# Streaming a small moving operand once instead of eleven times, and turning an eviction's walk round

## The chip, the cores and the metric

The kernel runs on one core of one Trainium2 chip. The metric is device time in microseconds (us) of one execution. The core has five engines that run their own instruction streams and meet at semaphores: PE (TensorE: matrix multiplication into PSUM), PEld (the same engine's weight loads, which overlap its matmuls), DVE (VectorE), ACT (ScalarE), POOL (GpSimd) and SP, which here only issues DMAs. In a matmul one operand is stationary (it is loaded into the array as weights, here nearly always 128 x 128) and the other is moving (its columns stream through the array); the moving operand's columns are the output's columns.

## What is computed

One layer of an encoder over 512 prompt tokens and 8 sequences of 16 new tokens (with 512 cached positions each), so 640 tokens of width 1024, in fp32. Cut to the parts that matter here:

```
ada = silu(c) @ w_ada + b_ada                      # 9 conditioning vectors c: 1 prompt + 8 samples; 1024 -> 6144
sh1, sc1, gt1, sh2, sc2, gt2 = split(ada)
h = rmsnorm(x, g_mix_pre) * (1 + sc1) + sh1
sb_q, sb_k, sb_v, q_lat, ckv, krope = split(h @ w_in)
sb_o  = stick_breaking_attention(sb_q, sb_k, sb_v)          # 8 heads x 64
mla_o = latent_attention(q_lat, ckv, krope)                 # 8 heads
merged = concat(rmsnorm(sb_o), rmsnorm(mla_o))
x = x + gt1 * rmsnorm(merged @ w_out)
h2 = rmsnorm(x, g_ffn_pre) * (1 + sc2) + sh2
# PEER: 8 heads pick their 16 best of 128 x 128 experts by two keys (i1, i2)
idx, gate = top16(...)                             # per token: 128 pairs of keys with a gate each
act = gelu(h2 @ u_experts.T) * gate                # only at the chosen experts
x = x + gt2 * rmsnorm(act @ v_experts)
```

## The kernel before

The program is a row of eight phases, each with its own semaphores and a barrier of all engines behind it: condition_and_project, latents, prompt_attention, sample_attention, merge, keys, gates, experts. Within a phase the order on each engine is the order in which its block is written; nothing else schedules it.

**Small moving operands.** Four places multiply a full 128 x 128 weight tile by an operand that has few columns of its own, and repeat these columns by a broadcast read until they are about 96. `WIDE = 96` and `COPIES = WIDE // NC_ + 1` = 11 set that, with `NC_` = 9 conditioning vectors.

- The conditioning of the first phase (L383): 16 output tiles of `ada` with 8 matmuls each, weights `wada` as they arrive by DMA (eight loads of 1 MB), moving operand `cT[:, k, :]`, 9 columns, streamed 11 times = 99 columns. Each output tile writes 99 PSUM columns, of which the first 9 are kept; the next tile overwrites the rest. VectorE's `adaT` (L477) waits for the last of them, and with it the rest of the phase: the modulated input `hT`, its split into `hin` and the split of the input weights `win`.
- The conditioning of prompt_attention (L936): the other 32 output tiles, two in each of 16 rounds. A round is one block of 128 queries and one pair of heads; in PE's order a round is: transposes of the softmax weights (L915 on `pr`), the next round's latent scores (L903, L905), values (L927 on `pT`), the next round's stick-breaking scores (L894), the conditioning (L936, 16 matmuls), transposes of the stick-breaking weights (L915 on `t`), values (L927 on `aT`).
- The scores of the 16 new keys in sample_attention (L1249, L1256, L1257): the 16 key columns are repeated to 96.
- The sums of squares in merge (L1478): 40 matmuls of squared outputs by a column of ones, repeated to 96, ahead of the output projection (L1494).

An fp32 matmul shows in the trace as two MATMUL records, each with a weight load of its own: the 16 matmuls of a round are 32 records.

**The gates phase.** For 384 of the tokens a dense table of gates is made, `gates[token block][key 2][key 1][token]`, in DRAM. A group is G = 4 tokens, and there are 96 groups. For a group VectorE writes the one-hot rows `first` (L1858, L1862) and `second` (L1863), ScalarE scales three rows of `first` by the tokens' gates (`weigh`, L1899, three instructions; the fourth row is scaled on VectorE), PE multiplies `second` by `first` for each token (L1879), and ScalarE copies the result, 4 tokens x 128 keys in one PSUM bank, into `stage` (L1906). `stage` is [128 partitions, 128 keys, 64 tokens]; when its 64 tokens are full SP stores its 4 MB to DRAM (L1843), and there are two of it. PSUM holds a token's 128 keys side by side; `stage` holds a key's 64 tokens side by side, so the eviction transposes key and token:

```
act.activation(stage[e][:, :, bass.ds(at, G)].rearrange("p i n -> p n i"),
               PS[:, g, :].rearrange("p (n i) -> p n i", n=G), ACT.Copy)
```

It walks a token's 128 keys inside: it reads PSUM element after element and writes each element 64 elements (256 bytes) behind the last. On ScalarE `weigh` of the next group stands ahead of the eviction of this one. Buffers `first`, `second` and PSUM banks are four deep. The experts phase reads the table back (`gt`, from `gates`), after the last store.

Of the kernel before, what the change touches and what calls it, by code (L numbers as in the profile page):

```python
# [65 lines left out]
NC_ = 1 + NSEQ  # L66


WIDE = 96
COPIES = WIDE // NC_ + 1  # L70


HI, LO = 0, 1
# [110 lines left out]
def phase_condition_and_project(nc, A, env):  # L184
# [54 lines left out]
    with nc.Block() as block:  # L239
# [130 lines left out]
        def _(pe):  # L370
# [7 lines left out]
            for i in range(NWA):  # L378
                pe.wait_ge(wada_in[i], 16)
                for j in range(WA):  # L380
                    m = i * WA + j
                    for k in range(KD):
                        mm = pe.matmul(PS[:, 2, m * NC_:(m + COPIES) * NC_], wada[i][:, k, j * P:(j + 1) * P],  # L383
                                       cT[:, k, :].unsqueeze(1).broadcast_to((P, COPIES, NC_)), start=k == 0, stop=k == KD - 1)
            mm.then_inc(ada_psum, 1)
# [407 lines left out]
def phase_prompt_attention(nc, A, env):  # L793
# [29 lines left out]
    with nc.Block() as block:  # L823
# [64 lines left out]
        def _(pe):  # L888
# [42 lines left out]
            def conditioning(r):  # L931
                pe.wait_ge(wada_in[r % 2], 16 * (r // 2 + 1))
                for j in range(2):
                    m = 2 * r + j
                    for k in range(KD):
                        mm = pe.matmul(PS[:, 6, P + m * NC_:P + (m + COPIES) * NC_], wada[r % 2][:, k, j * P:(j + 1) * P],  # L936
                                       cT[:, k, :].unsqueeze(1).broadcast_to((P, COPIES, NC_)), start=k == 0, stop=k == KD - 1)
                mm.then_inc(S["ada_psum"], 1)
# [76 lines left out]
def phase_sample_attention(nc, A, env):  # L1015
# [9 lines left out]
    z, s = flat[:, 0:KEYS], flat[:, 1024:1024 + KEYS]  # L1025
    s_new = flat[:, 1024 + PAST:1024 + PAST + WIDE]
    kc = [sb("kc0", 46, [P, KBLK, SBW]), sb("kc1", 99, [P, KBLK, SBW])]
# [24 lines left out]
    def new_cols(b, step=STEP):  # L1052
        return bass.ds(SEQ + b * step, step)

    def wide(cols):

        return cols.unsqueeze(1).broadcast_to((cols.shape[0], WIDE // STEP, STEP))

# [53 lines left out]
    with nc.Block() as block:  # L1112
# [104 lines left out]
        def _(pe):  # L1217
# [25 lines left out]
            def scores(b):  # L1243
# [4 lines left out]
                for c in range(CQ):  # L1248
                    mm = pe.matmul(flat[:, PAST:PAST + WIDE], qblk[:, c, :], wide(kT[:, c, new_cols(b)]), start=c == 0, stop=c == CQ - 1)  # L1249
                mm.then_inc(S["z_psum"], 1)  # L1250
# [126 lines left out]
def phase_merge(nc, A, env):  # L1377
# [26 lines left out]
    with nc.Block() as block:  # L1404
# [58 lines left out]
        def _(pe):  # L1463
# [11 lines left out]
            for t in range(NT):  # L1475
                for g in range(2):
                    for c in range(CW):
                        mm = pe.matmul(PS[:, 0, 2 * t + g:2 * t + g + WIDE], sq[:, g * CW + c, t * P:(t + 1) * P],  # L1478
                                       C["ones"][:, 0:1].broadcast_to((P, WIDE)),
                                       start=c == 0, stop=c == CW - 1)  # L1480
# [312 lines left out]
def phase_gates(nc, A, env):  # L1793

    sb, sem, PS, C, sel = (env[k] for k in ("sb", "sem", "PS", "C", "sel"))
    hT = env["hT"]
    stage = [sb(f"stage{i}", 138 + 32 * i, [P, NKEYS, TB]) for i in range(2)]
    G = 4
# [15 lines left out]
    def loop(eng, body, edge=None):  # L1814

        def groups(pair, e, i, last):
            for g in range(G):
                body(pair * (2 * PB) + i * G + (e * PB + g), g, e, i * (G * G) + g * G, pair * (2 * TB) + i * (G * G) + (e * TB + g * G),
                     last and g == G - 1)

        def block_of_tokens(pair, e, last):
            if edge:
                edge(pair, e)
            with eng.Fori(0, INNER - int(last)) as i:
                groups(pair, e, i, False)
            if last:
                groups(pair, e, INNER - 1, True)

        with eng.Fori(0, BLOCKS // 2 - 1) as pair:
            for e in range(2):  # L1830
                block_of_tokens(pair, e, False)
        for e in range(2):
            block_of_tokens(BLOCKS // 2 - 1, e, e == 1)

    with nc.Block() as block:
        @block.sync
        def _(sp):
            for i in range(len(u)):
                sp.dma_start(u[i][:], A["u_experts"][0, i * P:(i + 1) * P, :]).then_inc(u_in, 16)
            with sp.Fori(0, BLOCKS // 2) as pair:  # L1840
                for e in range(2):
                    sp.wait_ge(S["table_ready"], pair * (2 * PB) + (e + 1) * PB + G)
                    sp.dma_start(A["gates"][pair * 2 + e], stage[e][:]).then_inc(stored[e], 16)  # L1843
            sp.wait_ge(u_in, 16 * len(u))

        @block.gpsimd
        def _(pool):
            pool.tensor_copy(h[0][:], dense).then_inc(h_split, 1)
            pool.wait_ge(h_split, 1)
            pool.tensor_tensor(h[1][:], dense, h[0][:], ALU.subtract).then_inc(h_split, 1)  # L1850

        @block.vector
        def _(dve):
            def body(n, g, e, at, token, last):

                dve.wait_ge(S["hot_used"], n + 1)

                dve.tensor_tensor(first[g][:, 0:G - 1, :], C["iota"].unsqueeze(1).broadcast_to((P, G - 1, NKEYS)),  # L1858
                                  sel[:, 0, bass.ds(token, G - 1)].unsqueeze(2).broadcast_to((P, G - 1, NKEYS)), ALU.is_equal
                                  ).then_inc(S["marked"], 1)  # L1860
                col = bass.ds(token + (G - 1), 1)
                dve.tensor_scalar(first[g][:, G - 1, :], C["iota"], sel[:, 0, col], sel[:, 2, col], ALU.is_equal, ALU.mult)  # L1862
                dve.tensor_tensor(second[g][:], C["iota"].unsqueeze(1).broadcast_to((P, G, NKEYS)),  # L1863
                                  sel[:, 1, bass.ds(token, G)].unsqueeze(2).broadcast_to((P, G, NKEYS)), ALU.is_equal
                                  ).then_inc(S["hot_ready"], 1)

            loop(dve, body)

        @block.tensor
        def _(pe):  # L1870

            pe.sem_inc(S["hot_used"], G)

            def body(n, g, e, at, token, last):
                pe.wait_ge(S["hot_ready"], n + 1)
                pe.wait_ge(S["weighed"], n + 1)
                pe.wait_ge(S["table_ready"], n + 1)
                for j in range(G):
                    mm = pe.matmul(PS[:, g, j * NKEYS:(j + 1) * NKEYS], second[g][:, j, :], first[g][:, j, :], start=True, stop=True)  # L1879
                mm.then_inc(S["hot_used"], 1)  # L1880

            loop(pe, body)

        @block.scalar
        def _(act):

            act.sem_inc(S["table_ready"], G)
            for e in range(2):
                act.sem_inc(stored[e], 16)

            def edge(pair, e):

                act.wait_ge(stored[e], pair * 16 + 16)

            def weigh(n, g, token):

                act.wait_ge(S["marked"], n + 1)
                for j in range(G - 1):
                    ins = act.activation(first[g][:, j, :], first[g][:, j, :], ACT.Copy, scale=sel[:, 2, bass.ds(token + j, 1)])  # L1899
                ins.then_inc(S["weighed"], 1)  # L1900

            def body(n, g, e, at, token, last):
                if not last:
                    weigh(n + 1, (g + 1) % G, token + G)
                act.wait_ge(S["hot_used"], n + G + 1)
                act.activation(stage[e][:, :, bass.ds(at, G)].rearrange("p i n -> p n i"), PS[:, g, :].rearrange("p (n i) -> p n i", n=G),  # L1906
                               ACT.Copy).then_inc(S["table_ready"], 1)

            weigh(0, 0, 0)
            loop(act, body, edge)  # L1910
# [329 lines left out]
```

## Time and profile before

| | us |
|---|---|
| median of 3 runs (2400.85 to 2405.74) | 2402.19 |
| the profiled execution | 2401.34 |
| its span in the trace | 2399.6 |

The phases can be told by their lines: conditioning and projection 0 to about 185 us, latents to 262, prompt attention to 446, sample attention to 645, merge to about 750, keys to 994, gates 995 to 1170, experts from 1170 to the end. The profile's page lists busy time by engine, the span in 40 slices of 60 us (one digit each), the groups of instructions by line, and the chain of work that ended last. PEclk is TensorE's granted clock: 9 or 1.00 is the upper of its two levels (2.4 GHz), 5 or 0.50 the lower one (1.2 GHz). In a table by stretches the figure behind an engine's busy time in brackets is the number of records that touch the stretch, so a record that crosses its edge counts on both sides.

### The profile page before, as it was taken

What the parts mean: (1) busy time and instruction counts of PE and PEld (TensorE: products, weight loads), DVE (VectorE), ACT (ScalarE), POOL (GpSimd) and SP (SyncE); (2) the same over time, 40 slices, a digit from 0 to 9 for tenths busy, and PEclk for the clock granted to TensorE, in tenths of its full rate; (3) what the DMA queues carried; (4) which work ended last, traced back from release to release, by engine and by line L of the source; (5) the groups of instructions that cost most, each with busy time, mean ns of one, the idle gap of its engine ahead of it and who ended that gap; (6) DMA issues with size and microseconds to landing.
All of it is one profiled execution on the core that took longest, in us unless ns stands there. A gap on an engine that the chain in (4) does not pass through costs nothing.

```text
span 2399.6 us, 34976 instructions
## 1 busy us (share of the span) xinstructions
PE 2093.4 (87%) x12419; PEld 1826.7 (76%) x12419; DVE 1635.9 (68%) x3217; ACT 839.6 (35%) x1532; POOL 876.6 (37%) x708
## 2 busy tenths in 40 slices
PE   6997888688897993266499999999999999999997
PEld 6894676466755993155489989899889899999986
DVE  2413355334333899988478888888888888888888
ACT  2303344222321111299533333333333333333333
POOL 0001111000000000100167667767667667777762
PEclk9998999899998996599899999999999999999999
DMA  7311232333221000033699999999999999999994
GB/s 247 107 36 52 88 106 89 119 101 130 104 106 73 1 2 1 35 140 140 262 330 366 366 350 373 361 356 368 347 368 363 357 370 356 367 369 354 368 358 176
DMA packets 193494, 537.67 MB, mean 224 GB/s; under 512 B 19797, under 2 KB 76410, under 8 KB 191610
## 3 DMA queue, kind: packets, MB, share of 16 engines
q1 hardware_dynamic: 119376, 267.53, 31.4%
q0 software_dynamic: 73728, 268.47, 29.3%
q8 instruction: 44, 0.72, 0.1%
q10 hardware_dynamic: 298, 0.55, 0.1%
q14 instruction: 48, 0.39, 0.0%
HBM read 505.35 MB, written 31.15 MB: 224 GB/s over the span
## 4 chain that ended last, share of the span: by engine, by line
PE 47%; DMA 4%; issue 3%; DVE 2%; ACT 2%; SPq 0%; ACTq 0%; DVEq 0%; POOLq 0%; POOL 0%
PE PS L2107 20%; PE PS L2119 19%; PE PS L2096 4%; DMA u<-in_u_experts 3%; PE PS L1879 3%; ACT first L1899 1%; DMA vraw<-in_v_experts 1%; DMA gates<-stage 1%; DVE vacc L2170 0%; DVE first L1862 0%; DVE v_l L2197 0%; DVE rows L2156 0%; DVE yo L2183 0%; DVE yo L2187 0%; ACT stage L1906 0%
## 5 line engine op out<-in xcount | busy, mean ns | idle before, releaser
L2022 POOL DMA_INDIRECT rows<-in_u_experts,eidx x256 | 424.4, 1658 | 247.7 <-POOLq L160 166.9
L2107 PE MATMUL PS<-h_hi,uT_h 128*128 128x384 f32 x1024 | 355.4, 347 | 0.0
L2107 PE MATMUL PS<-h_hi,uT_l 128*128 128x384 f32 x1024 | 345.0, 337 | 0.0
L2107 PE MATMUL PS<-h_lo,uT_h 128*128 128x384 f32 x1024 | 344.0, 336 | 0.0
L2170 DVE SCALAR_TENSOR_TENSOR vacc<-rows,egate,vacc 128x1024 f32<-128x1024 f32 x254 | 329.6, 1298 | 2.2
L2146 DVE TENSOR_TENSOR uT_l<-PS,uT_h 128x512 fp32r<-128x512 f32 x256 | 177.2, 692 | 202.7 <-ACT uT_h L2042 202.7
L2156 DVE SCALAR_TENSOR_TENSOR rows<-rows,htok 128x1024 f32<-128x1024 f32 x256 | 310.1, 1216 | 6.6 <-DMA rows<-in_u_experts,eidx 6.5
L2119 PE MATMUL PS<-v_h,a_h 128*128 128x512 f32 x768 | 310.9, 405 | 0.0
L2119 PE MATMUL PS<-v_l,a_h 128*128 128x512 f32 x768 | 300.0, 391 | 0.0
L2022 POOL DMA_INDIRECT rows<-in_v_experts,eidx x256 | 271.4, 1060 | 58.9 <-issue 43.0
L2042 ACT ACTIVATE uT_h<-PS 128x512 fp32r<-128x512 f32 x256 | 153.1, 598 | 367.4 <-PE PS L2096 367.4
L2119 PE MATMUL PS<-v_h,a_l 128*128 128x512 f32 x768 | 238.1, 391 | 0.0
L2035 POOL TENSOR_TENSOR gl<-gl,gt 128x384 f32<-128x384 f32 x128 | 133.9, 1046 | 236.0 <-ACT gl L2067 236.0
L2107 PEld LDWEIGHTS PS<-h_lo,uT_h 128*128 128x128 f32 x1024 | 194.0, 189 | 0.0
L2107 PEld LDWEIGHTS PS<-h_hi,uT_h 128*128 128x128 f32 x1024 | 193.9, 189 | 0.0
L2107 PEld LDWEIGHTS PS<-h_hi,uT_l 128*128 128x128 f32 x1024 | 193.3, 189 | 0.0
L2096 PE MATMUL PS<-const,u 128*128 128x128 f32 x1024 | 155.9, 275 | 33.0 <-DVE uT_l L2146 25.1
L2067 ACT ACTIVATE gl<-PS 128x384 f32<-128x384 f32 x128 | 62.9, 491 | 335.0 <-PE PS L2107 335.0
L2096 PEld LDWEIGHTS PS<-const,u 128*128 128x128 f32 x1024 | 126.8, 141 | 59.0 <-DVE uT_l L2146 26.0
L2119 PEld LDWEIGHTS PS<-v_h,a_l 128*128 128x128 f32 x768 | 144.3, 188 | 31.3
L1879 PE MATMUL PS<-first,second 128*128 128x128 f32 x768 | 109.7, 287 | 64.8 <-issue 43.4
L2197 DVE TENSOR_TENSOR v_l<-vraw,v_h 128x1024 fp32r<-128x1024 f32 x128 | 156.1, 1220 | 14.7 <-ACT v_h L2062 14.7
(342 smaller groups left out, 3618.1 us busy)
## 6 DMA issues: line engine op xcount, KB each, us to landing
u<-in_u_experts SPq DMA_DIRECT2D x128, 512.0 KB, 8.1
vraw<-in_v_experts SPq DMA_DIRECT2D x128, 512.0 KB, 5.7
gates<-stage SPq DMA_DIRECT2D x6, 4096.0 KB, 11.5
gt<-gates SPq DMA_DIRECT2D x32, 768.0 KB, 9.6
wada_b<-in_w_ada SPq DMA_DIRECT2D x16, 1024.0 KB, 5.1
wada<-in_w_ada SPq DMA_DIRECT2D x8, 1024.0 KB, 11.9
kc<-in_cache_sb_k SPq DMA_DIRECT2D x8, 1024.0 KB, 7.3
vc<-in_cache_sb_v SPq DMA_DIRECT2D x8, 1024.0 KB, 5.4
```

The lines of the kernel that those rows point to most:

```text
L1879: mm = pe.matmul(PS[:, g, j * NKEYS:(j + 1) * NKEYS], second[g][:, j, :], first[g][:, j, :], start=True, stop=True)
L2022: pool.indirect_dma_start(out=rows[n % R][:], out_offset=None, in_=A["u_experts" if kind == "u" else "v_experts"][0], in_offset=bass.Indir ...
L2035: pool.tensor_tensor(act_by_block, act_by_block, gt[e][:, :, c, :], ALU.mult).then_inc(S["weighed"], 1)
L2042: act.activation(uT[q % 2][HI][:, 4 * b:4 * b + 4, :], PS[:, 0, :].rearrange("p (k n) -> p k n", k=4), ACT.Copy).then_inc(S["uT_hi"], 1)
L2067: act.activation(gl[q % 2][:], PS[:, 1, 0:DN], ACT.Gelu).then_inc(S["gelu"], 1)
L2096: mm = pe.transpose(PS[:, 0, j * P:(j + 1) * P], u[q % UR][:, k * P:(k + 1) * P], ident)
L2107: mm = pe.matmul(PS[:, 1, 0:DN], uT[q % 2][w][:, k, :], h[m][:, k, :], start=k == 0 and (w, m) == PASSES[0], stop=k == KD - 1 and (w, m) = ...
L2119: mm = pe.matmul(PS[:, 2 + 2 * t + b, :], a[q % 2][w][:, t * P:(t + 1) * P], v[q % 2][m][:, b * 512:(b + 1) * 512], start=fresh and (w, m) ...
L2146: dve.tensor_tensor(uT[q % 2][LO][:, 4 * b:4 * b + 4, :], PS[:, 0, :].rearrange("p (k n) -> p k n", k=4), uT[q % 2][HI][:, 4 * b:4 * b + 4 ...
L2156: dve.scalar_tensor_tensor(out=row[:], in0=row[:], scalar=1.0, in1=htok[:, t, :], op0=ALU.mult, op1=ALU.mult, accum_out=dots[:, t, j:j + 1 ...
L2170: dve.scalar_tensor_tensor(out=vacc[:, t, :], in0=row[:], scalar=egate[:, t, j:j + 1], in1=vacc[:, t, :], op0=ALU.mult, op1=ALU.add).then_ ...
L2197: dve.tensor_tensor(v[q % 2][LO][:], vraw[q % 2][:], v[q % 2][HI][:], ALU.subtract).then_inc(S["v_lo"], 1)
```

## The change

`WIDE` becomes 16 and `COPIES` becomes 1. The conditioning matmuls stream their 9 columns once, the new keys' scores their 16 columns once, and the sums of squares 16 columns of ones. What is kept of the outputs is the same, and no instruction is added, removed or moved: PE has the same list with other shapes. The eviction of a group of gates swaps its two walks: it reads PSUM with the four tokens inside (each element 128 elements, 512 bytes, behind the last) and writes `stage` in runs of four neighbouring elements, with the 128 keys outside.

```
-WIDE = 96
-COPIES = WIDE // NC_ + 1
+WIDE = 16
+COPIES = 1
...
                 act.wait_ge(S["hot_used"], n + G + 1)
-                act.activation(stage[e][:, :, bass.ds(at, G)].rearrange("p i n -> p n i"), PS[:, g, :].rearrange("p (n i) -> p n i", n=G),
+                act.activation(stage[e][:, :, bass.ds(at, G)], PS[:, g, :].rearrange("p (n i) -> p i n", n=G),
                                ACT.Copy).then_inc(S["table_ready"], 1)
```

On PE, in a round of prompt attention whose blocks are two wide (`-` before, `+` now; the last figures are the output's partitions and columns and how many in a row):

```order
 L894 MATMUL PS<-kT,qz_1333 128x256
 L894 MATMUL PS<-kT,qz_1334 128x256
-L936 MATMUL PS<-cT,wada_b_1846 128x99 x16
+L936 MATMUL PS<-cT,wada_b_1846 128x9 x16
 L915 MATMUL PS<-const,t_1841 128x128 x2
 L927 MATMUL PS<-aT,vt 64x128 x2
```

Nothing moved: the conditioning stands where it stood, between the stick-breaking scores of the next round and the transposes of this one, and only its columns fell from 99 to 9.

On ACT, in the loop of the gates phase:

```order
 L1905 REGISTER_ALU
 L1906 ISA
-L1906 ACTIVATE stage_7322<-PS 128x4x128
+L1906 ACTIVATE stage_7322<-PS 128x128x4
 L1897 REGISTER_ALU
 L1899 ISA
```

Here too the place is the same; the eviction's shape turned from 4 tokens of 128 keys to 128 keys of 4 tokens.

## Rows read from the trace of the kernel before

**Rows 1.** The page: busy time of each engine, and the granted clock by slices.
```profile
PE 2093.4 (87%) x12419; PEld 1826.7 (76%) x12419; DVE 1635.9 (68%) x3217; ACT 839.6 (35%) x1532; POOL 876.6 (37%) x708
...
PEclk9998999899998996599899999999999999999999
```

**Rows 2.** Groups by line: line, engine, shapes, count | busy us, mean ns of one.
```profile
L1664 PE MATMUL PS<-hT,wq 128*128 128x128 f32 x1280 | 147.3, 277 | 0.0
...
L936 PE MATMUL PS<-cT,wada_b 128*128 128x99 f32 x512 | 62.1, 282 | 0.0
...
L1494 PE MATMUL PS<-wout,osT 128*128 128x512 f32 x80 | 35.2, 593 | 0.4 <-DVE stat L1533 0.4
...
L1478 PE MATMUL PS<-const,sq 128*128 128x96 f32 x80 | 9.1, 275 | 0.0
```

**Rows 3.** Stretches: us, busy us (records) of PE, PEld, DVE, ACT, POOL; PEclk; DMA.
```profile
800.00:850.00 50.00, 50.00 (x449) 50.00 (x449) 48.73 (x275) 7.16 (x12) 0.00 (x0) 1.00 0.01 2
...
658.30:667.30 9.00, 9.00 (x82) 8.87 (x80) 0.00 (x0) 2.31 (x2) 0.00 (x0) 1.00 1.04 417
...
271.60:275.00 3.40, 3.40 (x18) 3.40 (x18) 1.02 (x4) 1.38 (x4) 0.72 (x1) 0.50 0.00 2
...
667.40:740.00 72.60, 72.31 (x192) 33.77 (x192) 26.53 (x43) 20.73 (x34) 0.00 (x0) 1.00 0.11 44
```

**Rows 4.** Stretches of PE alone around three falls of the clock.
```profile
47.00:49.70 2.70, 0.00 (x0) 1.00 0.00 0
49.70:56.60 6.90, 3.30 (x8) 0.51 0.03 3
...
261.20:262.80 1.60, 0.00 (x0) 1.00 0.00 0
262.80:264.40 1.60, 1.58 (x12) 1.00 0.32 53
264.40:264.70 0.30, 0.00 (x0) 1.00 0.75 195
264.70:275.00 10.30, 7.48 (x35) 0.50 0.58 191
...
438.90:442.20 3.30, 3.30 (x19) 0.50 0.02 5
```

**Rows 5.** Timeline of PE's first conditioning: start, us, line; then a wait on it.
```profile
11.24 20.16 PE L383 MATMUL PS<-cT,wada 128*128 128x99 f32 x160 [4.88 <-DMA wada<-in_w_ada]
34.02 10.96 PE L383 MATMUL PS<-cT,wada 128*128 128x99 f32 x96 [2.62 <-DMA wada<-in_w_ada]
...
DVE adaT L477 <- PE PS L383: 11.1, 1, 11.1
```

**Rows 6.** Timeline of PE over one round of prompt attention, cut.
```profile
305.06 3.71 PE L936 MATMUL PS<-cT,wada_b 128*128 128x99 f32 x32
308.60 0.60 PE L915 MATMUL PS<-const,t 128*128 128x128 f32 x4
309.77 0.67 PE L927 MATMUL PS<-aT,vt 128*64 128x128 f32 x8 [0.56 <-ACT aT L868]
...
313.10 0.67 PE L927 MATMUL PS<-pT,vm 128*64 128x128 f32 x8 [0.77 <-issue]
...
314.66 3.71 PE L936 MATMUL PS<-cT,wada_b 128*128 128x99 f32 x32
```

**Rows 7.** Timeline of the gates phase, one group on ACT.
```profile
1080.64 1.27 ACT L1906 ACTIVATE stage<-PS 128x512 f32 x1
...
1081.49 1.17 ACT L1899 ACTIVATE first<-first,sel 128x128 f32<-128x128 f32 x3
1082.33 1.28 ACT L1906 ACTIVATE stage<-PS 128x512 f32 x1
```

**Rows 8.** The same phase at its start, DVE without waits.
```profile
1007.02 0.55 DVE L1858 TENSOR_TENSOR first<-const,sel 128x384 f32<-128x384 f32 x1
...
1008.34 0.55 DVE L1858 TENSOR_TENSOR first<-const,sel 128x384 f32<-128x384 f32 x1
```

**Rows 9.** A stretch of it, columns as in rows 3; ACT's plain eviction; the chain.
```profile
1010.00:1168.00 158.00, 105.58 (x749) 90.51 (x750) 129.53 (x276) 158.00 (x373) 0.00 (x0) 1.00 0.31 133
...
L1622 ACT ACTIVATE qp<-PS 128x512 f32<-128x512 f32 x20 | 11.9, 597 | 132.9 <-PE PS L1664 132.9
...
1169.80 14.16 DMA gates<-stage
```

## The prediction

> **What bounds the kernel now.** The page first [rows 1]: PE is busy for 87% of the span and the granted clock is at its upper level in most slices; no other engine is near. But the change touches only five places, and each has a limit of its own, so I read them by stretches.
>
> In the merge's sums of squares PE's weight loads are busy for 8.87 of 9.00 us, with about 80 records: 0.112 us each, at 96 columns. In the keys phase, at 128 columns, 449 records fill 50 us on PE and on PEld: 0.111 us each [rows 2, 3]. So between 96 and 128 columns the pace does not move: the weight load sets it. What streaming itself costs is read at 512 columns, where 80 records are busy for 35.2 us, 0.44 us each or 0.86 ns a column [rows 2]: 99 columns are 85 ns, 9 columns 8 ns, both below 111. **The narrow operand therefore saves nothing** as long as the clock stays, and the first part of the change is about the clock alone.
>
> What the clock does is seen in rows 3 and 4. At the lower level the whole array is slower, weight loads too: 18 records touch a 3.40 us stretch of L936 at 0.50, of which the two at its edges are cut, so some 16 in 3.40 us, 0.21 us each against 0.111. The clock fell after PE had been idle from 47.0 to 49.7 and then stayed low for 6.9 us, with PE back at work for 3.3 of them; it fell at 264.7 although PE had been at work for 1.58 of the 3.5 us before; another low stretch lasted 3.3 us [rows 4]. And it stayed up over 72.6 us of 512-column projection in which weight loads were busy for only 33.77 us [rows 3]. So it holds with many columns and few weight loads. The reverse, weight loads back to back with next to no columns, stands nowhere in this trace: every matmul here has 96 columns or more. That is the first unknown.
>
> In the gates phase ACT is busy for 158.00 of 158 us; DVE for 129.5, PE for 105.6 [rows 9]. ACT is the bound, and a group takes 1.69 us from eviction to eviction: 0.85 until the next scaling starts, 0.84 for three scalings [rows 7]. The eviction's 0.85 us is 1.66 ns an element; a plain 512-element eviction is 0.597 us from start to end against 1.28 here [rows 9, 7], though both read PSUM in order. What differs is the write, one element every 256 bytes. DVE without waits comes round in 1.33 us [rows 8].
>
> **The change, part by part.**
>
> *Conditioning of the first phase.* 256 records (160 + 96). They start at 11.24 and end at 44.98 [rows 5], and DVE waits 11.1 us for them, so their end is the phase's path. If the narrow stream does not bring the clock up, each takes 0.21 us: 53.8 us, ending at 65.0, 20 us later. The DMA waits that lie between them today (4.88 before the first, 2.62 before the second part) cannot give that back: the loads come faster than such a PE consumes them. Bounds: 0 and +22 (0.222 us a record). Value: +20.
>
> *Conditioning in prompt attention.* A round at this width takes 9.60 us (305.06 to 314.66); PE waits for 0.56 and 0.77 of it, so PE is its bound, and 3.6 us of it are the 32 narrow records [rows 6]. There are 16 rounds. Lower bound 0 (the clock stays up). If the clock falls once a round, PE's work in the low stretch takes twice its time, so half the stretch is lost: 3.3 and 6.9 us of low clock [rows 4] cost 1.65 and 3.45 us, 16 rounds 26 to 55 us. The upper bound, the whole stage at the lower level, would double some 8.3 us a round, +133. The 6 us of full-width records between two conditionings speak for the short end, and some low stretches will lie partly on the waits: I take 2.2 us a round, +35.
>
> *New keys' scores.* 14 records per sequence lie between 512-column records that keep the clock; the last one of a chain is shorter by some 70 ns of streaming (80 columns at 0.86). Eight sequences, two chains: below 1.2 us. I take 0, bounds -1 and +2.
>
> *Sums of squares.* 9 us of PE alone, 80 records, with the projection right behind them [rows 3]. If the clock falls midway, 3.3 to 6.9 us more; the work behind it is PE's too. I take +5, bounds 0 and +10.
>
> *Eviction.* The write becomes runs of four neighbouring elements, so what doubled the walk should go; but the read becomes one element every 512 bytes of PSUM, and that is the second unknown: no row has such a read. Bounds: if it is free, the eviction's share falls from 0.85 to about 0.50 (the 0.597 of a plain one less the overlap with what follows), ACT needs 0.84 + 0.50 = 1.34 a group, DVE 1.33. With two engines that close I take 1.38: 95 x (1.69 - 1.38) = -29, at best -33. If the strided read costs what the strided write does, 0. If it costs twice that, the eviction takes 1.70 and the group 2.54: +81. I take -29: the plain eviction is the nearest row, in size, engine and source, and the only thing shown to slow ACT is the write. Whatever the phase gains or loses reaches the end: the store of the last block (1169.80, 14.16 us) is in the chain [rows 9], and the experts wait for it.
>
> The Trainium skill ("Advanced Engine Details and Errata", section "Memory Cachelines") says SBUF wants two hits on a 16-byte line and PSUM's lines are only 8 bytes, two fp32 values, which should be read as neighbours. With the first half the trace agrees: 1.66 ns an element where each write opens a new line. No run here shows the second; by it the new read opens a line per element, and the sum would lack the -29.
>
> *Sum.* 20 + 35 + 0 + 5 - 29 = +31. The profiled execution took 2401.34, 0.85 below the median; from it 2432, from the median **2433**.
>
> **The rivals.**
>
> 1. *The clock holds under narrow streams* (weight loads are activity enough). Then only the gates are left: -29, 2373. For it: at 47.0, where it fell, PE was wholly idle, and no row shows a fall while weight loads ran. Against: 264.7, where it fell with half the stretch at work [rows 4]: a narrow record streams 8 ns of 111. This is the one on the other side; it decides wherever the clock terms sum to less than 29 us. 10%, with the eviction's gain.
> 2. *The strided read costs as much as the strided write did.* The gates phase stays at 1.69 us a group, the clock falls: +60, 2462. 23%. This is also what the page's rule would make of it.
> 3. *The strided read costs more.* ACT at 2.1 to 2.5 us a group, +41 to +81, clock falls: 2503 to 2543. For it: PSUM and SBUF need not be alike. Against: no row. 18%; with a clock that holds, 2443 to 2483, 5%.
> 4. *Neither happens*: clock holds, eviction the same: 2402. 7%.
>
> That the change does not do what it says is excluded: PE's list shows 9 columns for 99.
>
> **How the numbers follow.** My forecast (clock falls, eviction gains) has 37%: that the clock falls I hold for likely by about 78 to 22, since what it held through was streaming. Its own range is 2398 to 2455 (conditioning in prompt attention at 0.6 to 3.4 us a round). For 8 in 10 I leave out rival 1 and the upper half of rival 3's first case: 2392 to 2510. What a measurement of this kernel tells from no change is about 0.2%, 5 us. Faster: rival 1 and a sliver of the forecast, 12%. Same: rival 4 and the forecast's low end, 9%. Slower: 79%.
>
> **What would show it.** L383: 256 records spread over 54 us without DMA waits, PEclk 0.50 until the projection, `adaT` waiting over 30 us (right), or 27 us and a DMA wait (rival 1). L936: 32 records in 3.5 us at 1.00, or 5 to 7 us at 0.50; the stage from 262 to 446 grows from 184 to some 219. L1478: 80 records in more than 9 us. L1906: mean near 0.6 us and groups 1.38 apart with DVE as busy as ACT (right); 1.69 (rival 2); above (rival 3). The prediction is wrong at its root if the clock stays at 1.00 through L383, and wrong in size if a fall's low stretch is longer than the rows show, since a long low stretch would take the scores and values with it.

## The result and the profile after

| us | before | after |
|---|---|---|
| median | 2403.97 (2400.85 to 2408.91) | 2452.14 (2440.87 to 2459.2) |
| profiled execution | 2401.34 | 2452.99 |
| its span | 2399.6 | 2451.2 |

The changed kernel takes 1.0194 times as long (interval 1.0151 to 1.0237), some 48 us more. Cut at the first and last PE records of each phase's lines, the two spans differ by: first conditioning +21.3, input projection and latents +3.0, prompt attention +46.4, sample attention -0.5, the merge's rows -2.5, sums of squares +3.8, projection +2.6, keys -0.3, gates -23.9, experts +1.8. That is all of the +51.6.

The page of the changed kernel, against [rows 1]:

```profile
PE 2181.4 (89%) x12419; PEld 1904.4 (78%) x12419; DVE 1634.8 (67%) x3217; ACT 814.9 (33%) x1532; POOL 877.0 (36%) x708
...
PEclk9998767779999899669979999999999999999998
```

PE does the same 12419 records in 88 us more, and PEld in 78 us more. ACT lost 25 us of busy time, all of it in the gates phase (163.7 us there before, 138.1 now). The clock's new low digits stand in the slices of latents' end and prompt attention (the fifth to ninth). The 8, 66 and 7 further on have their like before, and the merge's fall, told below, is too short to lower a slice's digit.

**First conditioning.** Timeline of PE and one wait of the changed kernel, against [rows 5]:

```profile
11.32 54.76 PE L383 MATMUL PS<-cT,wada 128*128 128x9 f32 x256 [4.88 <-DMA wada<-in_w_ada]
...
74.57 0.77 PE L415 MATMUL PS<-win_h,hin_hi 128*128 128x512 f32 x1 [4.99 <-DVE win_l L499]
...
78.12 0.63 PE L415 MATMUL PS<-win_h,hin_lo 128*128 128x512 f32 x1
...
79.32 0.40 PE L415 MATMUL PS<-win_h,hin_hi 128*128 128x512 f32 x1
```

```profile
DVE adaT L477 <- PE PS L383: 33.6, 1, 33.6
```

The 256 records now stand in one unbroken run, 0.214 us each: the second DMA wait of [rows 5] is gone, because PE has become slower than the loads. VectorE waits 33.6 us for it instead of 11.1, and the projection starts 21.3 us later. The trace holds the granted clock only from its first change, so the page's 1.00 says nothing here; the level is read from the records. Behind the conditioning the same 512-column record goes from 0.63 to 0.40 us in mid-stream at 78.5, so up to there PE was at its lower level. The kernel before has the same step from 0.63 to 0.40 us at 56.4, and there the trace does hold the rise, at the end of the stretch 49.7 to 56.6 of [rows 4]. And 0.214 us is also the pace of L936 where the trace says 0.50 (6.83 us for 32, below).

**Prompt attention.** Stretches of the changed kernel (us, busy us (records) of PE, PEld, DVE, ACT, POOL; PEclk; DMA). The first is the whole stage:

```profile
287.10:518.90 231.80, 213.52 (x1184) 179.62 (x1184) 97.32 (x191) 81.83 (x177) 23.14 (x32) 0.68 0.23 73
296.00:310.00 14.00, 13.52 (x65) 12.16 (x64) 3.96 (x15) 4.46 (x17) 1.45 (x2) 0.50 0.23 75
349.70:353.40 3.70, 3.70 (x35) 3.67 (x35) 1.47 (x4) 2.31 (x6) 0.70 (x1) 1.00 0.00 0
```

The same stage of the kernel before:

```profile
262.80:448.20 185.40, 156.97 (x1184) 132.15 (x1184) 96.48 (x191) 80.77 (x177) 23.15 (x32) 0.96 0.28 92
```

With two levels, a mean of 0.68 over 231.8 us is some 148 us at the lower one, against some 15 us before. PE's busy time grew by 56.6 us, the stage by 46.4.

Timeline of PE in the changed kernel: the first round's conditioning, then one round with blocks two wide, against [rows 6].

```profile
297.13 6.83 PE L936 MATMUL PS<-cT,wada_b 128*128 128x9 f32 x32
...
349.73 3.63 PE L936 MATMUL PS<-cT,wada_b 128*128 128x9 f32 x32
353.22 0.64 PE L915 MATMUL PS<-const,t 128*128 128x128 f32 x4
354.42 0.66 PE L927 MATMUL PS<-aT,vt 128*64 128x128 f32 x8 [0.56 <-ACT aT L868]
355.01 1.01 PE L915 MATMUL PS<-const,pr 128*128 128x128 f32 x4
...
360.08 3.63 PE L936 MATMUL PS<-cT,wada_b 128*128 128x9 f32 x32
```

Where the clock is up, the 32 narrow records take 3.63 us, the pace of the wide ones (3.71). They cost nothing in themselves. What pays is the full-width work behind them: L915 on `pr` takes 1.01 us, where the kernel before needs 0.66. Two lines of the kernel before, its first conditioning and that transposition:

```profile
271.56 5.37 PE L936 MATMUL PS<-cT,wada_b 128*128 128x99 f32 x32
...
310.36 0.66 PE L915 MATMUL PS<-const,pr 128*128 128x128 f32 x4
```

The first of them starts at the lower level too ([rows 3], 271.60 to 275.00 at 0.50), and the clock comes up while its 99-column records run: 5.37 us for 32, and 3.71 in the next round. In the changed kernel the first conditioning takes 6.83 us, and the clock is still at 0.50 behind it. The groups by line say the same of the whole stage (count | busy us, mean ns of one | idle before). Before:

```profile
L936 PE MATMUL PS<-cT,wada_b 128*128 128x99 f32 x512 | 62.1, 282 | 0.0
L903 PE MATMUL PS<-kmT,qmT 96*128 96x128 f32 (+3 forms) x64 | 23.0, 443 | 0.0
...
L927 PE MATMUL PS<-pT,vm 128*64 128x128 f32 x160 | 15.9, 290 | 15.8 <-issue 14.9 <-DVE pT L969 0.8
L927 PE MATMUL PS<-aT,vt 128*64 128x128 f32 x160 | 15.1, 280 | 10.3 <-ACT aT L868 9.8 <-DVE aT L969 0.5
```

After:

```profile
L936 PE MATMUL PS<-cT,wada_b 128*128 128x9 f32 x512 | 76.6, 292 | 0.0
L903 PE MATMUL PS<-kmT,qmT 96*128 96x128 f32 (+3 forms) x64 | 32.8, 609 | 0.0
...
L927 PE MATMUL PS<-aT,vt 128*64 128x128 f32 x160 | 25.4, 406 | 10.1 <-ACT aT L868 9.7 <-DVE aT L969 0.5
...
L927 PE MATMUL PS<-pT,vm 128*64 128x128 f32 x160 | 17.8, 315 | 5.9 <-issue 5.0 <-DVE pT L969 0.8
```

The conditioning's own records grew by 14.5 us, a quarter of it; L903 alone, whose shape did not change, grew by 9.8 and L927 on `aT` by 10.3. Some 10 us of the growth fell into a wait that was there anyway: `issue` ahead of L927 on `pT` went from 14.9 to 5.0.

**Sums of squares.** Stretches of the changed kernel, against the first of 9.00 us in [rows 3]:

```profile
726.00:730.80 4.80, 4.80 (x46) 4.80 (x44) 0.00 (x0) 2.31 (x2) 0.00 (x0) 0.98 1.03 411
730.80:739.20 8.40, 8.05 (x39) 7.97 (x39) 0.17 (x1) 0.14 (x1) 0.00 (x0) 0.50 1.03 417
739.20:744.20 5.00, 5.00 (x6) 2.13 (x7) 0.22 (x1) 0.07 (x1) 0.00 (x0) 0.50 1.01 423
```

This is the plainest row of the case. PE and PEld are both busy for 4.80 of 4.80 us with 16-column records, nothing waits, and the clock falls in mid-stream. It had been at 1.00 with PE at work since 718.6. The projection's first 512-column records then run low too.

**Gates.** ACT's eviction, all of it (records, then min/median/max ns, first and last start), in the kernel before and in the changed one:

```profile
L1906 ACT ACTIVATE stage<-PS x96: 1024/1276/1296, 1008.0 to 1168.6; 128x512 f32 x92, 128x512 f32<-128x512 f32 x4
```

```profile
L1906 ACT ACTIVATE stage<-PS x96: 572/597/598, 1081.7 to 1218.9; 128x512 f32 x92, 128x512 f32<-128x512 f32 x4
```

And a timeline of ACT, PE and VectorE in the changed kernel, against [rows 7]:

```profile
1130.34 0.60 ACT L1906 ACTIVATE stage<-PS 128x512 f32 x1
...
1130.83 0.97 ACT L1899 ACTIVATE first<-first,sel 128x128 f32<-128x128 f32 x3
...
1131.71 0.58 ACT L1906 ACTIVATE stage<-PS 128x512 f32 x1
...
1131.91 1.13 PE L1879 MATMUL PS<-first,second 128*128 128x128 f32 x8 [0.34 <-DVE second L1863]
...
1133.17 0.60 ACT L1906 ACTIVATE stage<-PS 128x512 f32 x1
1133.18 0.56 DVE L1858 TENSOR_TENSOR first<-const,sel 128x384 f32<-128x384 f32 x1
```

The eviction is 597 ns, the very figure of the plain one in [rows 9], and from its start to the next scaling's pass 0.49 us, 0.85 before: reading PSUM in steps of 512 bytes costs nothing that shows, and runs of four elements have made the write plain. Groups are (1218.9 - 1081.7) / 95 = 1.444 us apart, 1.69 before. They are 1.37 and 1.46 apart in the rows. From the eviction at 1130.34 it takes 0.49 us until the scalings start at 1130.83; these end at 1131.80, PE's eight records of that group start at 1131.91 and end at 1133.04, and only then can the group's eviction start, at 1133.17. That chain is 2.83 us long, and in it two groups go by: 1.415 us each. Once in four groups the scalings start 0.11 us later (0.60 us behind their eviction), which makes up the rest to 1.444. ACT's own work alone would allow some 1.35, as the run with scaling two groups ahead shows below, so the chain through PE sets the pace. The trace puts PE's wait down to VectorE's `second`, the last signal before it; counted group by group, that of the same group had been ready for some 3 us, and PE starts 0.10 us behind the scaling. VectorE is up to four groups ahead and itself waits for PE: its L1858 at 1133.18 starts right behind PE's end.

### The profile page after: what moved, and what is told of

It reads as the page before. It is cut to its first block, busy times and chain, and to the rows that moved or that the text cites. A ratio compares the mean times of both kernels' runs of the same rounds, so it can differ in the third digit from the quotient of the medians.

```text
span 2451.2 us, 34976 instructions
## 1 busy us (share of the span) xinstructions
PE 2181.4 (89%) x12419; PEld 1904.4 (78%) x12419; DVE 1634.8 (67%) x3217; ACT 814.9 (33%) x1532; POOL 877.0 (36%) x708
## 4 chain that ended last, share of the span: by engine, by line
PE 40%; DMA 6%; DVE 6%; issue 2%; DVEq 1%; ACT 1%; SPq 0%; POOLq 0%; POOL 0%
PE PS L2107 18%; PE PS L2119 18%; DMA u<-in_u_experts 5%; PE PS L2096 4%; DVE second L1863 2%; DVE first L1862 1%; DMA vraw<-in_v_experts 1%; DVE first L1858 1%; DMA gates<-stage 1%; DVE vacc L2170 1%; DVE v_l L2197 0%; DVE rows L2156 0%; PE PS L1879 0%; ACT uT_h L2042 0%; DVE yo L2183 0%
## 5 line engine op out<-in xcount | busy, mean ns | idle before, releaser
L2119 PEld LDWEIGHTS PS<-v_l,a_h 128*128 128x128 f32 x768 | 144.8, 189 | 25.8
```

The source lines that it names most:

```text
L2119: mm = pe.matmul(PS[:, 2 + 2 * t + b, :], a[q % 2][w][:, t * P:(t + 1) * P], v[q % 2][m][:, b * 512:(b + 1) * 512], start=fresh and (w, m) ...
```

## The experiments

The theory going in: every loss is the clock, which falls where weight loads run back to back with few columns streaming, and the full-width work behind pays for it; the eviction is a gain of its own. Rivals: that narrow records or the fuller loads cost something in themselves; that one place makes the whole loss; that the strided read or the experts' phase takes part of it. The first four and the last four experiments ran beside the same runs of the kernel before (2406.98 and 2404.87 us).

**Each half alone.** First the narrow operands with the old eviction:

```
-WIDE = 96
-COPIES = WIDE // NC_ + 1
+WIDE = 16
+COPIES = 1
```

> The narrow operands alone, eviction as before. Theory (the clock falls under narrow streams, and the eviction's new walk gains 23 us by itself): the stages that the change slowed stay as slow, and the gates phase is back at 1.69 us a group, so 2404 + 73 = about 2477 us. Rival (the two parts depend on one another, a faster gates phase taking its time back from the experts): about 2452, as the whole change.

Measured 2476.75, ratio 1.0287 (1.0266 to 1.0308), +69.8 us. Then the new walk alone:

```
-act.activation(stage[e][:, :, bass.ds(at, G)].rearrange("p i n -> p n i"), PS[:, g, :].rearrange("p (n i) -> p n i", n=G),
+act.activation(stage[e][:, :, bass.ds(at, G)], PS[:, g, :].rearrange("p (n i) -> p i n", n=G),
```

> The eviction's new walk alone, operands at 96 to 99 columns. Theory: gates phase 1.44 us a group, every other stage as before: 2404 - 23 = about 2381 us. Rival (the 0.597 us of the eviction was bought by a PE that was slower elsewhere, or the experts give it back): 2395 to 2404.

Measured 2378.05, ratio 0.9885 (0.9867 to 0.9904), -28.9 us; its gates stage is 155.0 us against 179.6, its groups 1.436 apart. So the change joins a loss and a gain that, as far as these runs can tell, have nothing to do with each other: 69.8 - 28.9 = 41, and the change measured 48 with an interval of 36 to 57.

**One place of the narrow operand at a time.** Only L383 (L936 likewise in the run after it):

```
-mm = pe.matmul(PS[:, 6, m * NC_:(m + COPIES) * NC_], ...
-               cT[:, k, :].unsqueeze(1).broadcast_to((P, COPIES, NC_)), ...
+mm = pe.matmul(PS[:, 6, m * NC_:(m + 1) * NC_], ...
+               cT[:, k, :].unsqueeze(1).broadcast_to((P, 1, NC_)), ...
```

> Only the first phase's conditioning at 9 columns. Theory (clock at its lower level through all 256 records, 0.213 us each): L383 ends 21 us later, nothing else moves: 2404 + 21 = 2425 us. Rival (the fall belongs to the whole program's PE load and not to this stretch): under +10.

Measured 2428.64, ratio 1.0091 (1.0061 to 1.012), +21.7. Timeline of its PE:

```profile
11.62 54.75 PE L383 MATMUL PS<-cT,wada 128*128 128x9 f32 x256 [4.86 <-DMA wada<-in_w_ada]
```

The run of records is the changed kernel's, and prompt attention (185.1 us) and gates (179.6) are those of before. The experts, whose time differs from execution to execution, took 1234.6 us in this profile and 1228.4 in that of before.

> Only the conditioning in prompt attention at 9 columns. Theory (the clock falls in most rounds and takes the round's full-width work with it): stage 46 us longer, 2404 + 46 = 2450 us, PEclk in that stage about 0.7, and rounds at 1.00 show the 32 records in 3.6 us as before. Rival (narrow records are slow in themselves): the 32 records over 4 us also where PEclk is 1.00; the first four rounds would not differ from the others, and the time of L915, L903, L927 stays as it was.

Measured 2451.5, ratio 1.019 (1.0157 to 1.0223), +44.5: prompt attention makes nearly two thirds of the narrow loss. At 1.00 its 32 records take 3.63 us, so the rival, narrow records slow in themselves, falls. Last, the two remaining places (`WIDE = 16`, `COPIES` kept at 11):

> Only the new keys' scores and the sums of squares at 16 columns, both conditionings at 99, eviction as before. Theory (the clock falls in the 9 us of the sums of squares alone): that stretch and the start of the projection 4 to 7 us longer, sample attention unchanged: 2407 to 2412 us. Rival (the scores let the clock fall too, once per sequence): 2420 us and above, with PEclk below 1.00 in the middle of sample attention.

Measured 2413.65, ratio 1.0026 (1.0008 to 1.0045), +8.8. Stretches of its trace, sample attention and then the later part of the sums of squares:

```profile
448.00:645.00 197.00, 162.76 (x1041) 124.78 (x1040) 67.14 (x153) 54.52 (x101) 6.29 (x25) 0.96 0.36 114
...
663.00:673.40 10.40, 10.05 (x47) 9.97 (x48) 0.29 (x2) 0.21 (x1) 0.00 (x0) 0.50 1.02 419
```

The new keys' scores leave sample attention where it was (200.4 us, 200.5 before). The sums of squares fall to 0.50 as in the changed kernel and cost 5.7 us there and 2.3 in the projection behind: 8 us, one more than the theory's upper end. The three parts sum to 21.7 + 44.5 + 8.8 = 75 against 69.8 together: they add up within what single runs spread (the changed kernel alone spreads over 18 us, and its mean granted clock goes with it, from 0.932 in the shortest execution to 0.925 in the longest).

**Shorter narrow runs.** L936 narrow, its 32 records cut in two, 16 ahead of the transposes of `t` and 16 behind them (only the calls are shown):

```
-conditioning(r)
+conditioning(r, 0)
 transposes(r, t2 ...)
+conditioning(r, 1)
```

> As the kernel with only prompt attention's conditioning at 9 columns, but its 32 records are split: 16 stay where they were, 16 stand behind the transposes of the stick-breaking weights, ahead of the values that wait for the eviction. Theory A (what counts is how long PE streams next to nothing in one piece): no 3.5 us piece is left, fewer falls, the stage gains 15 us or more over the unsplit one: about 2430 us. Theory B (what counts is the mean over the round, which stays): falls as before, only the wait of 0.5 to 0.8 us a round is covered: about 2440 us.

Measured 2420.4, ratio 1.0072 (1.0044 to 1.0101), +15.5 against +44.5 unsplit. The whole stage, unsplit and then split:

```profile
266.10:501.90 235.80, 217.64 (x1184) 183.40 (x1184) 97.25 (x191) 82.13 (x177) 23.19 (x32) 0.67 0.22 72
```

```profile
264.80:472.90 208.10, 194.86 (x1184) 167.83 (x1184) 96.10 (x191) 80.85 (x177) 23.15 (x32) 0.75 0.25 82
```

The same records, in another order, hold the clock at 0.75 instead of 0.67, and PE's busy time falls by 22.8 us. What a narrow record costs thus depends on the order of the work around it, which is Theory A's side, and the time is 10 us below its forecast. But the clock did not come back: 0.75 is far from 0.96, and in the first four rounds both halves take 3.42 us, the low pace. The other 4.9 of the stage's 27.7 us are idle time of PE, not the clock: the second half stands where PE waited for `aT`, as the next pair shows.

**Two edits on the new walk.** The chain in the gates phase runs scaling, PE, eviction. Scaling two groups ahead cuts it (operands wide, walk new):

```
-     last and g == G - 1)
+     last and g >= G - 2)
...
-weigh(n + 1, (g + 1) % G, token + G)
+weigh(n + 2, (g + 2) % G, token + 2 * G)
...
+weigh(1, 1, G)            # once, ahead of the loop
```

> The new walk with full-width operands, and ScalarE scales two groups ahead of the eviction and not one. Theory (1.44 us a group is ScalarE's own 1.33 and a wait of 0.04 to 0.14 for PE, which starts a group only when its scaling is done): the wait goes, 1.33 to 1.36 a group, 95 groups, 8 to 10 us less than the walk alone: about 2369 us. Rival (VectorE or ScalarE sets 1.44 by itself): no change, 2378 us.

Measured 2371.81, ratio 0.9861 (0.9822 to 0.990). Its ACT, and then the same stretch of 120 us with scaling one ahead (the new walk alone) and two ahead:

```profile
1119.50 0.84 ACT L1906 ACTIVATE stage<-PS 128x512 f32 x1
1119.97 1.24 ACT L1899 ACTIVATE first<-first,sel 128x128 f32<-128x128 f32 x3
1120.85 0.85 ACT L1906 ACTIVATE stage<-PS 128x512 f32 x1
```

```profile
1020.00:1140.00 120.00, 94.32 (x669) 80.95 (x670) 116.89 (x254) 119.60 (x335) 0.00 (x0) 1.00 0.41 175
```

```profile
1020.00:1140.00 120.00, 100.02 (x711) 85.67 (x709) 120.00 (x271) 120.00 (x356) 0.00 (x0) 1.00 0.41 175
```

Evictions are now 1.35 apart, VectorE and ACT are both busy all the time, and the gates stage is 146.9 us against 155.0. The eviction's own record got longer, though its instruction is the same:

```profile
L1906 ACT ACTIVATE stage<-PS x96: 576/740/907, 1016.6 to 1144.2; 128x512 f32 x92, 128x512 f32<-128x512 f32 x4
```

Why is not shown. The slot from its start to the next scaling's is 0.47 us all the same, so an eviction's price is to be read from the slot, not from the length of its record. The stages show the 8 us; the two ratios overlap.

The other edit is the split of the conditioning with wide records, added to that kernel:

> The one before, and prompt attention's conditioning, at 99 columns, split as in the narrow one. Theory (PE is that stage's bound and idles 0.5 to 0.8 us a round for the eviction between transposes and values): 16 rounds, 8 to 13 us less again: about 2359 us. Rival (the stick-breaking weights are ready late, so that the transposes, which now come 1.8 us sooner, wait for them): no gain, 2369 us or above.

Measured 2363.12, ratio 0.9832 (0.9796 to 0.9867), the fastest of all. PE in one round:

```profile
307.65 1.92 PE L936 MATMUL PS<-cT,wada_b 128*128 128x99 f32 x16
309.41 0.60 PE L915 MATMUL PS<-const,t 128*128 128x128 f32 x4
309.85 1.93 PE L936 MATMUL PS<-cT,wada_b 128*128 128x99 f32 x16
311.71 0.66 PE L927 MATMUL PS<-aT,vt 128*64 128x128 f32 x8
```

PE's waits in the stage without the split, and with it (us in total, times, longest):

```profile
PE PS L927 <- issue: 14.9, 14, 3.5
PE PS L927 <- ACT aT L868: 9.8, 15, 0.9
```

```profile
PE PS L927 <- issue: 18.3, 18, 3.5
```

The second half of the conditioning covers PE's wait for `aT`; that wait is gone, some 3 us of it come back as `issue`, and the stage falls from 186.5 to 178.7 us at the same clock (0.95). With narrow records the cover was worth 4.9 us, since more came back there (`issue` 4.7 to 9.9); the other 22.8 were the clock.

## Why the prediction was right, and where it was mis-sized

It named 2433 with a range of 2392 to 2510, slower; 2452 lies inside. Its terms add up to +31, and the two spans differ by 51.6: 11.4 us of the gap are prompt attention and 5.1 the gates, and both were missed to the same side. Each term:

- **The narrow operand saves nothing while the clock stays.** Right: 3.63 us for 32 narrow records at 1.00, 3.71 wide.
- **The clock falls under narrow streams** (rivals 1 and 4 fall). Right: 4.80 of 4.80 us busy and then 0.50. The Trainium skill ("TensorE: Matmul & The Clock Gate", section "HAM oscillation — how this bites in real kernels") names idle gaps of PE as what brings the clock down. The trace shows a fall without one (726.00 to 730.80), so for this kernel the rule is too narrow.
- **L383, +20.** +21.3 and, alone, +21.7; the run without DMA waits and `adaT` over 30 us came as said. The sign it called decisive, PEclk 0.50 there, could not be read, since the trace has no clock so early; the pace of the records stands in for it. Its upper bound is mis-added: 0.222 us a record end at 68.1, +23 and not +22.
- **L936, +35, the step that was too small.** The sum took 2.2 us a round. From the fifth conditioning to the last (349.73 to 506.58 after, 305.06 to 440.13 before) the rounds grew by 21.8 us, 2.0 each over 11: that was sized right. The first four rounds grew by 52.6 - 33.5 = 19.1 us, 4.8 each. There blocks are one wide, with less full-width work between two conditionings (L903 at 128 columns in most, not 256), and the clock never rose at all: 0.50 throughout, not once down and up again. That the smaller work is the reason is argued, not shown; shown is that with 99 columns the clock came up within the first round. The prediction priced all sixteen rounds by the wide one in [rows 6]; it had named a long low stretch as what would make it wrong in size. The rest, some 5 us, is the stage's edges, the last conditioning at 7.00 us among them.
- **New keys' scores, 0.** Right: -0.5, and unchanged alone.
- **Sums of squares, +5.** +3.8 and +2.6 behind it. The merge's rows ahead of them, -2.5, took 7.4 us also in the kernel with only prompt attention's conditioning narrow, so that is not the narrow sums' doing.
- **Eviction, -29.** Mechanism right, -23.9, and the slot of 0.50 came out at 0.49. The step that failed is the pace of 1.38, "two engines that close": the sum looked at ACT's and VectorE's work and left out the chain from scaling through PE's 1.13 us to the eviction, 1.415 us a group. In the kernel before that chain ran level with ACT's own work (there too an eviction starts 0.14 us behind PE's end), so the busy shares did not show it. With it cut, the pace is 1.35. The prediction also set a record of 1.28 us against a plain one of 0.597; the record of one and the same eviction runs from 0.58 to 0.91 us with the two-ahead scaling, so the slots, 0.85 and 0.49, are the fair pair. Rivals 2 and 3 fall. The Trainium skill ("Advanced Engine Details and Errata", section "Memory Cachelines") wants every two consecutive elements in PSUM contiguous and names matmuls as what slows down otherwise; this ScalarE read does not show it, 597 ns either way.
- **The ranges.** The forecast's own 2398 to 2455 does not follow from 0.6 to 3.4 us a round alone, which give 2408 to 2453 with the other terms held, and half of rival 3's first case ends at 2523, not at 2510. Neither changes where 2452 falls.

The +3.0 of input projection and latents is not the change's: the two kernels with wide conditioning and the edits of the last pair have 212.7 us there, the changed kernel 212.5, and the two with only L383 narrow or with the narrow conditioning split 209.5 and 209.7, as before (209.5). Why the clock falls there in some executions and not in others stays open, as does the experts' spread of 1224 to 1235 us, which carries some of the differences between single runs. What between two narrow runs is just enough to keep the clock was not settled: the split shows only that their order matters. No run tried a width between 16 and 96 columns, or an eviction that writes runs of two.

## What to carry to other kernels

Columns that a matmul computes for nothing can be free: here they cost no time, and without them the granted clock fell. Before narrowing a moving operand, look whether the weight load already sets the pace, and what full-width work stands behind to pay for a fall. When an eviction transposes, try the short contiguous runs on the write and the long steps on PSUM, as here. And after taking the bound away from one engine, add up the chain through the others, here scaling, matmul, eviction, before putting a number on the new pace.

## What the runs showed of the hardware

- The granted clock fell to 0.50 with PE and PEld busy for 4.80 of 4.80 us on 128 x 128 weight loads with 16 columns, and did not rise over 54.8 us of such loads with 9 columns (there by the pace of the records). With 96 columns it stayed at 1.00 over the same 80 records [rows 3].
- At the lower level weight loads slow down as matmuls do: 0.214 us a record against 0.111, beside 0.63 against 0.40 us for a 512-column matmul's record.
- ScalarE's copy of 512 elements holds the engine for 0.47 to 0.49 us until its next instruction starts with PSUM read in 512-byte steps and written in runs of four elements, and for 0.85 us with PSUM read in order and each element written 256 bytes behind the last. The records' medians are 597 and 1276 ns, but a record's length is not its price: the first kind has a median of 740 ns, at a slot of 0.47 us, in the run with scaling two groups ahead.
